# Four of eight copies of turned probabilities given to VectorE, four output weight units loaded into an earlier-freed buffer, and three engine orders rewritten, in a hybrid attention block on eight cores

## The chip, the cores and the metric

The kernel runs as one program on the 8 NeuronCores of one Trainium2 chip. Each core computes 64 of the 512 rows of the output, and no core waits for another. The metric is the device time in microseconds of the slowest core. Engine names are those of the profile: PE is TensorE's matmuls and PEld its weight loads, DVE is VectorE, ACT is ScalarE, POOL is GpSimd, SP is the engine whose queue issues every DMA here.

## The reference

One block of a decoder: adaLN modulation, one input projection, two groups of eight attention heads (a forgetting group, and a group whose keys are picked by an indexer with top-128), gates, one output projection, a gated residual and a final RMSNorm. SEQ is 512 and D_MODEL 1024.

```python
mod = c_act @ w_mod[layer] + b_mod[layer]
shift, scale, gate = jnp.split(mod, 3, axis=-1)
h = _rmsnorm(x, norm_gain[layer]) * (1.0 + scale[:, None, :]) + shift[:, None, :]
proj = h @ w_in[layer]
(q_a, k_a, v_a, f_logit, g_a, q_b, k_b, v_b, q_i, k_i, w_i, g_b) = jnp.split(proj, IN_SPLITS, axis=-1)
log_f = jax.nn.log_sigmoid((f_logit + b_forget[layer]).astype(jnp.float32))
y_a = fox_attention(q_a, k_a, v_a, log_f) * jax.nn.silu(g_a)      # softmax(qk/8 + cumulated log_f, causal) v
y_b = dsa_attention(q_b, k_b, v_b, q_i, k_i, w_i) * jax.nn.silu(g_b)   # softmax over the top 128 keys of each query
y = jnp.concatenate([y_a, y_b], axis=-1) @ w_out[layer]
x = x + gate[:, None, :] * y
return _rmsnorm(x, final_gain)
```

## The kernel before

**Weights as units.** All weights come as 45 units of 128x1024 float32 (512 KB). A unit is used as a high part and a low part, both in the format float32r: ACT rounds it (`split_hi`, L440), DVE or POOL subtracts (`split_lo`, L717 on DVE, L417 on POOL; `BY_VECTOR` says which units are DVE's), and PE multiplies by both. Units 0 to 7 are `first` and the keys, 8 to 28 projections of queries and values and the last keys (`k7`, unit 28), 29 to 36 the gates `ga` and `gb`, 37 to 44 the output projection. Eight more loads (`gate_t`) feed the eight `gate_sum` of DVE (L711), which reduce a 128x1024 tile with `c_act`.

**The ring.** `raw` has eight slots. The SP queue loads them in the order of `RING`, and each load waits until the unit eight places before it is used (`s_used`, counted by PE) or summed (`s_gs`, counted by DVE). Units 37 to 40 (`LATE`) are not in the ring. They have tiles of their own, `raw_late`, laid over `h_lo` in the kernel before, and so they are loaded once `k7`, the last reader of `h_lo`, is used. Their high parts, `w_hi_late`, lie in the second half of the modulation buffer `mod_in`, over the place of `idx_acc`.

**Stages of a core.** PE first projects the keys (L1068, L1076), then alternates between `own_unit(n, m)` (the core's own rows, L1100), `value_tile(hv, m, j)` (L1133) and, last, `key_part` (L1150). Between these lie small pieces: index scores, `logits(m)` for a couple of pairs (L1185, L1190), `transposes(p)` of the probabilities of pair p (L1201), `values(p)` (L1217), `own_transpose` (L1116), `gate_rows` (L1263), and at the end `out_pair` and `out_part` (L1236).

**A pair of heads.** For each of eight pairs p: `logits` on PE, `mask_logits` on DVE (L817), `soft` on ACT (L538), `invert` on DVE (L822, L824), `transposes` on PE into bank 6, `probs_copy` from that bank to `pt` (L545, on ACT), `values` on PE. `probs` and `pt` have two buffers, so `transposes(p)` waits for copy p-1 and `mask_logits(p)` for the transposes of p-2. The mask of pairs 4 to 7 needs the 16 rounds of top-k on DVE (`topk_round`), then `selected` (L879, L881) and ACT's `mask_copy` (L573).

**Order.** Each engine executes its instructions in the order in which the calls are written out. Nothing schedules them at run time: an instruction that waits holds up all behind it on its engine. `own_unit(2, 0)` waits for four masked logits, `logits(3)` for six, and `values(4)` for the first gate product.

Of the kernel before, what the change touches and what calls it, by code (L numbers as in the profile page):

```python
# [90 lines left out]
def build(nc, c_in, x_in, mod_t, gate_t, w_units, x_own, final_gain, out):  # L91
    ctx = ExitStack()
    with ctx:
# [17 lines left out]
        raw_late = [sb(f"raw_late{n}", [P, D_MODEL], at=a_hl + n * 4 * D_MODEL)[0] for n in range(len(LATE))]  # L111
        lo_late = [sb(f"w_lo_late{n}", [P, D_MODEL], F32R, at=a_hl + n * 4 * D_MODEL)[0] for n in range(len(LATE))]
# [12 lines left out]
        idx_acc, _, _ = sb("idx_acc", [P, SEQ], at=a_m2)  # L125
        hi_late = [sb(f"w_hi_late{n}", [P, D_MODEL], F32R, at=a_m2 + n * 4 * D_MODEL)[0] for n in range(len(LATE))]
# [9 lines left out]
        r_bc, a_r, _ = sb("r_bc", [P, SEQ])  # L136
        fold_f, _, _ = sb("fold_f", [P, HALF], at=a_r)
# [166 lines left out]
        def used(eng, what, part):  # L304
            eng.wait_ge(s_used, W_NO[what, part] + 1)
# [33 lines left out]
        def _(sp):  # L339
# [91 lines left out]
        def _(act):  # L431
            a = nc.scalar

            def split_hi(w):
                loaded(act, "w", w)
                if w in LATE:
                    act.wait_ge(s_if, 1)
                elif w >= HI:
                    act.wait_ge(s_used, hi_was(w) + 1)
                a.activation(hi_of(w), raw_of("w", w), ACT.Copy).then_inc(s_whi, 1)  # L440
# [140 lines left out]
            own_low()  # L581
            keys_copy(0)
            first_copy()
            keys_copy(1)
            keys_copy(2)
            keys_copy(4)
            keys_copy(5)
            index_keys()
            split_hi(13)
            split_hi(14)  # L590
            group_copy(0)
            split_hi(15)
            split_hi(16)
            queries(0)
            keys_copy(6)
            relu(0)
            split_hi(17)
            split_hi(18)
            relu(1)
# [3 lines left out]
            group_copy(1)  # L603
            queries(1)
            split_hi(19)
# [3 lines left out]
            soft(1)  # L609
            values_copy(0, 0)  # L610
            values_copy(0, 1)
            split_hi(22)
            split_hi(23)
            probs_copy(0)
            probs_copy(1)
            soft(2)
            values_copy(0, 2)
            values_copy(0, 3)
# [4 lines left out]
            probs_copy(2)  # L623
# [4 lines left out]
            values_copy(1, 0)  # L628
            split_hi(30)
            split_hi(31)  # L630
            values_copy(1, 1)
            values_copy(1, 2)
            values_copy(1, 3)
            split_hi(32)
            split_hi(33)
            split_hi(34)
            queries(2)
            probs_copy(3)
            keys_copy(7)
            mask_copy()  # L640
            split_hi(35)
            split_hi(36)
            soft(4)
            soft(5)
            group_copy(3)
            split_hi(37)
            split_hi(38)
            split_hi(39)
            split_hi(40)
            probs_copy(4)  # L650
            split_hi(41)
            group_copy(4)
            soft(6)
            gate_tanh(0)
            probs_copy(5)
            y_hi(0)
            soft(7)
            gate_tanh(1)
            split_hi(42)
            probs_copy(6)  # L660
            split_hi(43)
            split_hi(44)
            gate_copy()
            probs_copy(7)
            y_hi(1)
# [17 lines left out]
        def _(dve):  # L683
# [158 lines left out]

            def y_lo(n):
# [44 lines left out]
            selector()  # L888
            split_lo(W_NO["qi", 0])
# [4 lines left out]
            split_lo(W_NO["v0", 1])  # L894
            forget_in()
            weight_columns()
            accumulate(0)
            split_lo(W_NO["qa", 1])
# [5 lines left out]
            slopes()  # L904
            forget()
            group_sum(1)
            score_rows()
            gate_sum(1)
            topk_round(0)
            topk_round(1)  # L910
            topk_round(2)
            mask_logits(0)
            mask_logits(1)
            invert(0)
            split_lo(W_NO["qb", 1])
            invert(1)
            topk_round(3)
            topk_round(4)
            mask_logits(2)
            mask_logits(3)  # L920
            topk_round(5)
            gate_sum(2)
            gate_sum(3)
            gate_sum(4)
            invert(2)
            split_lo(W_NO["qb", 3])
            invert(3)
            split_lo(W_NO["v1", 1])
# [5 lines left out]
            topk_round(10)  # L934
            topk_round(11)
            topk_round(12)
            gate_sum(6)
            gate_sum(7)
# [3 lines left out]
            widen_gate()  # L942
            topk_round(14)
            topk_round(15)
            selected()
# [5 lines left out]
            split_lo(W_NO["gb", 3])  # L951
            invert(5)
            mask_logits(6)
            group_sum(3)
            mask_logits(7)
            group_sum(4)
            gate_mul(0)
            y_gate(0)
            invert(6)
            y_lo(0)  # L960
            split_lo(W_NO["out", 1])
            invert(7)
            split_lo(W_NO["out", 3])
            split_lo(W_NO["out", 5])
            gate_mul(1)
            y_gate(1)
            y_lo(1)
# [39 lines left out]
        def _(pe):  # L1007
# [28 lines left out]
            keep_warm(5)  # L1036
# [232 lines left out]
            own_unit(0, 2)  # L1269
            value_tile(0, 0, 1)  # L1270
            value_tile(0, 0, 0)
            own_unit(0, 3)
            index_weights()
            value_tile(0, 0, 2)
            own_transpose(0)
            value_tile(0, 1, 2)
            index(0)
            value_tile(0, 1, 1)
            index(1)
            value_tile(0, 1, 0)  # L1280
            value_tile(0, 0, 3)
# [5 lines left out]
            index_fold()  # L1287
            value_tile(0, 2, 0)
            own_transpose(1)
            value_tile(0, 2, 2)  # L1290
            value_tile(0, 2, 1)
            value_tile(0, 2, 3)
            logits(0)
            value_tile(0, 3, 0)
            value_tile(0, 3, 1)
            value_tile(0, 3, 2)
            value_tile(0, 3, 3)
            transposes(0)
            logits(1)
            transposes(1)  # L1300
            value_tile(1, 0, 0)
            own_unit(2, 0)
            own_unit(2, 1)
            value_tile(1, 0, 1)
            value_tile(1, 0, 2)
            value_tile(1, 0, 3)
            values(0)
            values(1)
            transposes(2)
            own_unit(2, 2)  # L1310
            own_unit(2, 3)
            value_tile(1, 1, 0)
            value_tile(1, 1, 2)
            value_tile(1, 1, 1)
            value_tile(1, 1, 3)
            value_tile(1, 2, 1)
            value_tile(1, 2, 0)
            value_tile(1, 2, 2)
            value_tile(1, 2, 3)
            value_tile(1, 3, 0)  # L1320
# [3 lines left out]
            key_part(0)  # L1324
            key_part(1)
            key_part(2)
            key_part(3)
            own_transpose(2)
            transposes(3)
            logits(2)  # L1330
            own_unit(3, 0)
            own_unit(3, 1)
            values(2)
            own_unit(3, 2)
            own_unit(3, 3)
            logits(3)
            own_unit(4, 0)
            transposes(4)
# [3 lines left out]
            own_transpose(3)  # L1342
            transposes(5)
            values(3)
            gate_rows()
            values(4)
            values(5)
            own_transpose(4)
            out_pair(0)
            transposes(6)  # L1350
            transposes(7)
            values(6)
            out_pair(1)
            out_pair(2)
            out_pair(3)
            values(7)
# [82 lines left out]
```

## Time and profile before

| | us |
|---|---|
| median of 3 runs | 179.37 |
| lowest and highest | 177.93, 181.53 |
| the profiled execution | 178.82 |
| span of its slowest core (core 1) | 177.0 |
| spans of its eight cores | 171.8 to 177.0 |

The span goes from a core's first instruction to its last. The profiled execution's time is 1.8 us more than its longest span. Unless another core is named, rows are those of core 1. A row of a timeline has start, duration, engine, line, operation, tiles, shapes and count, and in brackets how long the engine was idle before it and what released it.

### The profile page before, as it was taken

Reading aid. Unit: us, or ns where it says so; the run is one execution under the profiler, and the core shown is the slowest. Engines: PE = TensorE matmul, PEld = TensorE weight load, DVE = VectorE, ACT = ScalarE, POOL = GpSimd, SP = SyncE. Lnnn points to the kernel's source line nnn. Section 1 sums busy time; section 2 is a strip of 40 time slices with the busy share of each in tenths; the row PEclk is TensorE's granted clock in tenths of the full one; section 3 lists DMA queues with packets and bytes.
Section 4 is the critical chain, followed back from the end, with each engine's and each line's share of the span. In section 5 each row is a group of like instructions: output and inputs, shape, how many; then the busy total and the mean of one; then the engine's idle time right before and its main releaser. Section 6 shows DMA issues by size and latency. Waiting matters only on the chain.

```text
span 177.0 us, 2462 instructions; the slowest of 8 cores (171.8 to 177.0 us)
## 1 busy us (share of the span) xinstructions
PE 164.4 (93%) x888; PEld 128.4 (73%) x888; DVE 142.4 (80%) x234; ACT 103.8 (59%) x153; POOL 58.0 (33%) x41
## 2 busy tenths in 40 slices
PE   7989999999999999999999999999999989868950
PEld 4679987888888888857666868888888556656840
DVE  0456699999999994738998989999999999587472
ACT  2573445555544969669537956323586388689140
POOL 6600000000000060645009090055699146644411
PEclk9998799999999999999999999999999999999995
DMA  4999999999999428830897552999777399950001
GB/s 103 224 346 246 339 345 323 323 347 326 333 338 320 160 93 194 280 121 0 212 270 265 205 197 103 305 293 282 269 214 237 116 270 283 352 169 4 0 0 59
DMA packets 10253, 39.25 MB, mean 222 GB/s; under 512 B 1153, under 2 KB 1153, under 8 KB 9346
## 3 DMA queue, kind: packets, MB, share of 16 engines
q1 hardware_dynamic: 10242, 39.10, 69.8%
q8 instruction: 7, 0.11, 0.3%
q14 instruction: 4, 0.03, 0.0%
HBM read 38.83 MB, written 0.26 MB: 221 GB/s over the span
## 4 chain that ended last, share of the span: by engine, by line
PE 74%; DMA 12%; ACT 4%; DVE 3%; issue 3%; SPq 1%; POOL 0%; POOLq 0%; ACTq 0%; DVEq 0%
PE bank L1133 25%; PE bank L1068 19%; DMA raw<-w_units 7%; PE bank L1100 7%; DMA x_all<-x_in 5%; PE bank L1236 4%; PE bank L1076 3%; PE bank L1150 3%; PE bank L1217 2%; PE bank L1201 2%; PE bank L1190 2%; PE bank L1013 2%; DVE mod_in L700 1%; PE bank L1165 1%; PE bank L1031 1%
## 5 line engine op out<-in xcount | busy, mean ns | idle before, releaser
L417 POOL TENSOR_TENSOR w_lo<-raw,w_hi 128x1024 fp32r<-128x1024 f32 (+1 forms) x18 | 45.9, 2561 | 105.9 <-ACT w_hi L440 105.9
L440 ACT ACTIVATE w_hi<-raw 128x1024 fp32r<-128x1024 f32 x40 | 41.0, 1054 | 17.6 <-DMA raw<-w_units 17.5
L717 DVE TENSOR_TENSOR w_lo<-raw,w_hi 128x1024 fp32r<-128x1024 f32 (+1 forms) x24 | 28.6, 1206 | 3.5 <-ACT w_hi L440 2.7
L1133 PE MATMUL bank<-w_lo,h_hi 128*128 128x512 f32 x64 | 25.8, 404 | 0.0
L1133 PE MATMUL bank<-w_hi,h_hi 128*128 128x512 f32 x64 | 25.0, 390 | 0.0
L1133 PE MATMUL bank<-w_hi,h_lo 128*128 128x512 f32 x64 | 24.9, 390 | 0.0
L700 DVE CUSTOM_DVE_ANT_0 mod_in<-mod_in,c_act,x_all 128x1024 f32<-128x1024 f32 x16 | 20.0, 1280 | 0.3 <-DMA mod_in<-mod_t 0.3
L1100 PE MATMUL bank<-w_lo,h_hi 128*128 128x512 f32 x40 | 16.1, 403 | 0.0
L1133 PEld LDWEIGHTS bank<-w_lo,h_hi 128*128 128x128 f32 x64 | 12.0, 187 | 5.4 <-issue 2.4
L1100 PE MATMUL bank<-w_hi,h_hi 128*128 128x512 f32 x40 | 15.6, 391 | 0.0
L472 ACT ACTIVATE h_hi<-x_all,mod_c 128x512 fp32r<-128x512 f32 x8 | 6.5, 817 | 15.4 <-DVE mod_c L705 14.5
L1013 PE MATMUL bank<-ones 128*128 128x128 f32 x74 | 12.8, 339 | 1.8 <-POOL ones L393 1.0
L1068 PE MATMUL bank<-h_hi,w_hi 128*128 128x512 f32 x56 | 14.1, 394 | 0.3 <-ACT h_hi L472 0.2
L1013 PEld LDWEIGHTS bank<-ones 128*128 128x128 f32 x74 | 11.7, 245 | 3.5 <-issue 1.5
L1133 PEld LDWEIGHTS bank<-w_hi,h_hi 128*128 128x128 f32 x64 | 12.0, 188 | 2.6
L1068 PE MATMUL bank<-h_hi,w_lo 128*128 128x512 f32 x56 | 13.8, 389 | 0.0
L1068 PE MATMUL bank<-h_lo,w_hi 128*128 128x512 f32 x56 | 13.8, 389 | 0.0
L711 DVE CUSTOM_DVE_ANT_0 raw<-raw,c_act,x_all 128x1024 f32<-128x1024 f32 x8 | 13.6, 1727 | 0.2 <-DMA raw<-gate_t 0.2
L1133 PEld LDWEIGHTS bank<-w_hi,h_lo 128*128 128x128 f32 x64 | 12.0, 188 | 2.3
L1068 PEld LDWEIGHTS bank<-h_hi,w_hi 128*128 128x128 f32 x56 | 10.4, 188 | 3.0 <-ACT h_hi L472 0.9
L1068 PEld LDWEIGHTS bank<-h_lo,w_hi 128*128 128x128 f32 x56 | 10.5, 188 | 2.2
L1068 PEld LDWEIGHTS bank<-h_hi,w_lo 128*128 128x128 f32 x56 | 10.5, 188 | 2.2
(159 smaller groups left out, 282.7 us busy)
## 6 DMA issues: line engine op xcount, KB each, us to landing
raw<-w_units SPq DMA_DIRECT2D x40, 512.0 KB, 8.2
mod_in<-mod_t SPq DMA_DIRECT2D x7, 1024.0 KB, 15.4
raw<-gate_t SPq DMA_DIRECT2D x8, 512.0 KB, 5.9
raw_late<-w_units SPq DMA_DIRECT2D x4, 512.0 KB, 8.8
x_all<-x_in SPq DMA_DIRECT2D x2, 512.0 KB, 8.0
mod_in<-mod_t SPq DMA_DIRECT2D x2, 512.0 KB, 11.1
x_all<-x_in SPq DMA_DIRECT2D x1, 544.0 KB, 5.6
x_all<-x_in SPq DMA_DIRECT2D x2, 256.0 KB, 9.2
```

Of the source, the lines that this page charges most:

```text
L417: g.tensor_tensor(lo_of(w)[:, c], raw_of("w", w)[:, c], hi_of(w)[:, c].bitcast(F32), ALU.subtract)\
L440: a.activation(hi_of(w), raw_of("w", w), ACT.Copy).then_inc(s_whi, 1)
L472: a.activation(h_hi[:, k, 0:SEQ], xt[:, k, :], ACT.Identity, scale=mod_c[:, 2, k:k + 1], bias=mod_c[:, 0, k:k + 1]).then_inc(s_hhi, 1)
L700: v.tensor_tensor_reduce(m, m, c_act[:, :], 0.5, sm[:, b:b + 1], ALU.mult, ALU.add, mod_c[:, which, k:k + 1]).then_inc(s_mm, 1)
L711: v.tensor_tensor_reduce(m, m, c_act[:, :], 0.5, sm[:, S_GATE + n:S_GATE + n + 1], ALU.mult, ALU.add, gate_c[:, n:n + 1]).then_inc(s_gs, 1)
L717: v.tensor_tensor(lo_of(w)[:, c], raw_of("w", w)[:, c], hi_of(w)[:, c].bitcast(F32), ALU.subtract)\
L1013: t_.matmul(bank[b][:, 0:P], ones[:, :], ones[:, :], start=True, stop=True)
L1068: ins = t_.matmul(bank[t][:, :], w[:, t * P:(t + 1) * P], h[:, k, 0:SEQ], start=(k == 0 and n == 0), stop=False)
L1076: ins = t_.matmul(bank[t][:, :], w[:, t * P:(t + 1) * P], h[:, k, 0:SEQ], start=False, stop=(n == 2))
L1100: ins = t_.matmul(bank[pj_bank[n]][:, :], h_hi[:, kk, OWN_AT:SEQ + OWN], src[:, k * SEQ:(k + 1) * SEQ], start=(kk == 0 and i == 0), stop=( ...
L1133: ins = t_.matmul(bank[j][:, :], h[:, kk, j * P:(j + 1) * P], src[:, k * SEQ:(k + 1) * SEQ], start=(kk == 0 and n == 0), stop=(kk == KC - ...
L1236: ins = t_.matmul(bank[b][:, 0:width], y_t[:, p, :], src[:, c0:c0 + width], start=(p == 0 and n == 0), stop=(p == PAIRS - 1 and n == 1))
```

## The change

1. `probs_copy(4)` to `probs_copy(7)` become VectorE's `tensor_copy` instead of ScalarE's activation. The first four stay on ScalarE.
2. `raw_late` and `lo_late` move to the second half of the modulation buffer, `hi_late` moves over `h_lo`, and `idx_acc` gets memory of its own. The four loads are now issued behind gate load 0, and wait for all 16 sums over the modulation weights, which end before 60 us. The high parts of the four units now wait for `k7`.
3. The written orders of ACT, DVE and PE are new. One warm-up matmul of five near the start is dropped.

```diff
-        raw_late = [sb(f"raw_late{n}", [P, D_MODEL], at=a_hl + n * 4 * D_MODEL)[0] for n in range(len(LATE))]
-        lo_late = [sb(f"w_lo_late{n}", [P, D_MODEL], F32R, at=a_hl + n * 4 * D_MODEL)[0] for n in range(len(LATE))]
+        hi_late = [sb(f"w_hi_late{n}", [P, D_MODEL], F32R, at=a_hl + n * 4 * D_MODEL)[0] for n in range(len(LATE))]
...
-        idx_acc, _, _ = sb("idx_acc", [P, SEQ], at=a_m2)
-        hi_late = [sb(f"w_hi_late{n}", [P, D_MODEL], F32R, at=a_m2 + n * 4 * D_MODEL)[0] for n in range(len(LATE))]
+        raw_late = [sb(f"raw_late{n}", [P, D_MODEL], at=a_m2 + n * 4 * D_MODEL)[0] for n in range(len(LATE))]
+        lo_late = [sb(f"w_lo_late{n}", [P, D_MODEL], F32R, at=a_m2 + n * 4 * D_MODEL)[0] for n in range(len(LATE))]
...
+        idx_acc, _, _ = sb("idx_acc", [P, SEQ])
...
-                if e == RING_AT["w", LATE.stop]:
-
-                    used(sp, "k7", 0)
+                load_unit(e)
+                if e == RING_AT["g", 0]:
+
+                    sp.wait_ge(s_mm, 2 * KC)
                     for n, w in enumerate(LATE):
                         sp.dma_start(raw_late[n][:, :], w_units[w]).then_inc(s_rawl[n], 16)
-                load_unit(e)
...
                 if w in LATE:
-                    act.wait_ge(s_if, 1)
+                    used(act, "k7", 0)
...
+            def probs_copy(p):
+                dve.wait_ge(s_tr, p + 1)
+                if p >= 2:
+                    dve.wait_ge(s_pv, p - 1)
+                v.tensor_copy(pt[:, p % 2, :], bank[T_BANK][:, :]).then_inc(s_pt, 1)
...
-            gate_sum(1)
...
+            gate_sum(2)
+            mask_logits(2)
+            gate_sum(3)
+            mask_logits(3)
...
-            keep_warm(5)
+            keep_warm(4)
```

Engine ACT, from the softmax of pairs 4 and 5 on, in the kernel before. `w_hi_late0` to `w_hi_late3` are the high parts of units 37 to 40, `qrow` is a copy of an own-rows group, `g_th` a gate's tanh.

```order
L538 ACTIVATE probs_96,p_sum_118<-probs_96,l_min_117 128x512 x2
L525 ACTIVATE qrow_93<-bank4 64x512
L440 ACTIVATE w_hi_late0_71<-raw_late0_52 128x1024
L440 ACTIVATE w_hi_late1_72<-raw_late1_53 128x1024
L440 ACTIVATE w_hi_late2_73<-raw_late2_54 128x1024
L440 ACTIVATE w_hi_late3_74<-raw_late3_55 128x1024
L545 ACTIVATE pt_98<-bank6 128x512
L440 ACTIVATE w_hi_78<-raw_76 128x1024
L525 ACTIVATE qrow_93<-bank1 64x512
L538 ACTIVATE probs_96,p_sum_118<-probs_96,l_min_117 128x512
L562 ACTIVATE g_th_102<-bank4 128x256
L545 ACTIVATE pt_98<-bank6 128x512
```

The same stretch in the changed kernel.

```order
L538 ACTIVATE probs_96,p_sum_118<-probs_96,l_min_117 128x512 x2
L440 ACTIVATE w_hi_late0_52<-raw_late0_66 128x1024
L525 ACTIVATE qrow_93<-bank4 64x512
L440 ACTIVATE w_hi_late1_53<-raw_late1_67 128x1024
L440 ACTIVATE w_hi_late2_54<-raw_late2_68 128x1024
L538 ACTIVATE probs_96,p_sum_118<-probs_96,l_min_117 128x512
L440 ACTIVATE w_hi_late3_55<-raw_late3_69 128x1024
L562 ACTIVATE g_th_102<-bank4 128x256
L440 ACTIVATE w_hi_77<-raw_75 128x1024
L538 ACTIVATE probs_96,p_sum_118<-probs_96,l_min_117 128x512
L525 ACTIVATE qrow_93<-bank1 64x512
```

The copies to `pt` have left the row; the softmax of pair 6 now stands between the third and the fourth late unit.

Engine DVE, where those copies went, in the changed kernel: from the first `invert` behind the top-k mask to the second copy.

```order
L820 TENSOR_SCALAR probs_96<-probs_96,p_rec_119 128x512
L713 TENSOR_TENSOR w_lo_76<-raw_75,w_hi_77 128x1024
L843 COPY pt_98<-bank6 128x512
L799 TENSOR_TENSOR qrow_93<-bank4,qrow_93 64x512
L813 ISA probs_96,l_min_117<-bank5,tri_89 128x512
L813 ISA l_min_117 128x1
L818 RECIPROCAL p_rec_119<-p_sum_118 128x1
L820 TENSOR_SCALAR probs_96<-probs_96,p_rec_119 128x512
```

Behind the copy, which waits for PE's `transposes(4)`, stand the sum of own-rows group 3 (`qrow`), the mask of pair 6 and the `invert` of pair 5.

Engine DVE, at the masks of pairs 2 and 3 (into `probs` from banks 5 and 4), in the kernel before.

```order
L817 ISA probs_96,l_min_117<-bank5,tri_89 128x512
L817 ISA l_min_117 128x1
L817 ISA probs_96,l_min_117<-bank4,tri_89 128x512
L817 ISA l_min_117 128x1
L807 MAX top8_120<-score_91 64x8
```

And in the changed kernel.

```order
L707 ISA raw_75,gate_c_110<-raw_75,c_act_74,x_all_56 128x1024
L707 ISA gate_c_110 128x1
L813 ISA probs_96,l_min_117<-bank5,tri_89 128x512
L813 ISA l_min_117 128x1
L707 ISA raw_75,gate_c_110<-raw_75,c_act_74,x_all_56 128x1024
L707 ISA gate_c_110 128x1
L813 ISA probs_96,l_min_117<-bank4,tri_89 128x512
```

A `gate_sum` now stands between the two masks, and PE's `own_unit(2, 0)` waits for the second of them.

## Rows read from the trace of the kernel before

**Rows 1.** The page: busy time by engine; the chain's shares
```profile
PE 164.4 (93%) x888; PEld 128.4 (73%) x888; DVE 142.4 (80%) x234; ACT 103.8 (59%) x153; POOL 58.0 (33%) x41
...
PE 74%; DMA 12%; ACT 4%; DVE 3%; issue 3%; SPq 1%; POOL 0%; POOLq 0%; ACTq 0%; DVEq 0%
```
**Rows 2.** Spans and granted clock of two cores
```profile
core 4: 177.0 us, clock 0.981
core 5: 171.8 us, clock 0.988
```
**Rows 3.** The chain of core 4, then of core 5: key parts
```profile
132.91 5.45 PE bank L1150 x24
...
130.02 5.44 PE bank L1150 x24
```
**Rows 4.** Waits of PE, core 4, 134 to 172 us: total, times, longest
```profile
PE bank L1201 <- ACT pt L545: 2.6, 2, 1.9
...
PE bank L1217 <- ACT pt L545: 0.4, 1, 0.4
PE bank L1263 <- DVE l_min L817: 0.4, 1, 0.4
```
**Rows 5.** The same of core 5
```profile
PE bank L1201 <- ACT pt L545: 0.8, 1, 0.8
```
**Rows 6.** Timeline of ACT, core 4
```profile
151.93 1.06 ACT L440 ACTIVATE w_hi_late<-raw_late 128x1024 fp32r<-128x1024 f32 x1 [1.65 <-DMA raw_late<-w_units]
153.01 0.60 ACT L545 ACTIVATE pt<-bank 128x512 f32<-128x512 f32 x1
```
**Rows 7.** Timeline of SP: DMA issues
```profile
72.16 0.33 SPq L359 DMA_DIRECT2D raw<-gate_t  x1
83.03 0.33 SPq L359 DMA_DIRECT2D raw<-w_units  x1
...
137.93 3.08 SPq L379 DMA_DIRECT2D raw_late<-w_units  x4
```
**Rows 8.** The page: what the DMAs moved in 40 slices of 4.4 us
```profile
GB/s 103 224 346 246 339 345 323 323 347 326 333 338 320 160 93 194 280 121 0 212 270 265 205 197 103 305 293 282 269 214 237 116 270 283 352 169 4 0 0 59
```
**Rows 9.** Timelines of DVE and POOL: gate sums, unit splits, the mask
```profile
114.44 1.28 DVE L711 CUSTOM_DVE_ANT_0 raw<-raw,c_act,x_all 128x1024 f32<-128x1024 f32 x1
...
128.72 3.42 DVE L711 CUSTOM_DVE_ANT_0 raw<-raw,c_act,x_all 128x1024 f32<-128x1024 f32 x1
...
141.40 0.68 DVE L881 TENSOR_TENSOR tri<-score,tri 64x512 f32<-64x512 f32 x1
...
125.30 9.11 POOL L417 TENSOR_TENSOR w_lo<-raw,w_hi 128x1024 fp32r<-128x1024 f32 x3 [1.45 <-ACT w_hi L440]
```
**Rows 10.** Timelines of DVE and POOL: normalising, mask, PSUM reads
```profile
148.13 2.73 DVE L824 TENSOR_SCALAR probs<-probs,p_rec 128x512 f32<-128x512 f32 x1
150.78 0.68 DVE L817 CUSTOM_DVE_ANT_0 probs<-bank,tri 128x512 f32<-128x512 f32 x1
...
159.42 0.49 DVE L824 TENSOR_SCALAR probs<-probs,p_rec 128x512 f32<-128x512 f32 x1
...
78.05 0.75 DVE L865 TENSOR_SCALAR idx_acc<-bank,w_col 128x512 f32<-128x512 f32 x1 [3.91 <-ACT bank L534]
...
148.17 4.92 POOL L417 TENSOR_TENSOR w_lo_late<-raw_late,w_hi_late 128x1024 fp32r<-128x1024 f32 x2 [1.57 <-ACT w_hi_late L440]
```
**Rows 11.** The tile `pt`: ScalarE's copies, ns min/median/max, first and last start
```profile
L545 ACT ACTIVATE pt<-bank x8: 579/597/601, 102.9 to 162.9; 128x512 f32<-128x512 f32 x8
```
**Rows 12.** The chain of core 1: start, us, what
```profile
72.47 1.60 PE bank L1133 x6
...
106.35 1.82 PE bank L1100 x8
```
**Rows 13.** Busy time of each engine, core 1, 142 to 163 us
```profile
142.00:163.00 21.00, 17.11 (x161) 12.67 (x160) 17.50 (x30) 17.92 (x29) 11.30 (x5) 1.00 0.74 222
```

More of the change, by code:

```diff
@@ L934, in _ @@
             topk_round(10)
+            gate_sum(6)
             topk_round(11)
             topk_round(12)
-            gate_sum(6)
-            gate_sum(7)
             group_sum(2)
@@ L941, in _ @@
             split_lo(W_NO["ga", 1])
-            widen_gate()
+            gate_sum(7)
             topk_round(14)
             topk_round(15)
+            widen_gate()
             selected()
@@ L1269, in _ @@
             own_unit(0, 2)
+            value_tile(0, 0, 2)
             value_tile(0, 0, 1)
+            own_unit(0, 3)
             value_tile(0, 0, 0)
-            own_unit(0, 3)
+            own_transpose(0)
             index_weights()
-            value_tile(0, 0, 2)
-            own_transpose(0)
-            value_tile(0, 1, 2)
[L1277 to L1281, printed above, removed]
+            value_tile(0, 0, 3)
+            index(0)
+            value_tile(0, 1, 0)
+            index(1)
+            value_tile(0, 1, 1)
+            value_tile(0, 1, 2)
+            index_fold()
             value_tile(0, 1, 3)
@@ L1286, in _ @@
             own_unit(1, 3)
-            index_fold()
-            value_tile(0, 2, 0)
-            own_transpose(1)
             value_tile(0, 2, 2)
             value_tile(0, 2, 1)
+            own_transpose(1)
+            value_tile(0, 2, 0)
+            logits(0)
             value_tile(0, 2, 3)
-            logits(0)
             value_tile(0, 3, 0)
+            logits(1)
             value_tile(0, 3, 1)
+            transposes(0)
             value_tile(0, 3, 2)
+            transposes(1)
             value_tile(0, 3, 3)
[L1298 to L1301, printed above, removed]
             own_unit(2, 0)
             own_unit(2, 1)
+            values(0)
+            value_tile(1, 0, 0)
             value_tile(1, 0, 1)
@@ L1306, in _ @@
             value_tile(1, 0, 3)
-            values(0)
-            values(1)
-            transposes(2)
             own_unit(2, 2)
             own_unit(2, 3)
+            value_tile(1, 1, 1)
+            value_tile(1, 1, 2)
             value_tile(1, 1, 0)
-            value_tile(1, 1, 2)
-            value_tile(1, 1, 1)
             value_tile(1, 1, 3)
-            value_tile(1, 2, 1)
             value_tile(1, 2, 0)
             value_tile(1, 2, 2)
+            value_tile(1, 3, 0)
+            value_tile(1, 2, 1)
             value_tile(1, 2, 3)
-            value_tile(1, 3, 0)
+            key_part(0)
             value_tile(1, 3, 1)
@@ L1323, in _ @@
             value_tile(1, 3, 3)
-            key_part(0)
+            own_transpose(2)
             key_part(1)
             key_part(2)
+            transposes(2)
             key_part(3)
-            own_transpose(2)
+            own_unit(3, 0)
+            values(1)
             transposes(3)
             logits(2)
-            own_unit(3, 0)
+            values(2)
+            values(3)
             own_unit(3, 1)
-            values(2)
             own_unit(3, 2)
             own_unit(3, 3)
+            transposes(4)
             logits(3)
             own_unit(4, 0)
-            transposes(4)
+            own_transpose(3)
+            transposes(5)
             own_unit(4, 1)
@@ L1341, in _ @@
             own_unit(4, 3)
[L1342 to L1345, printed above, removed]
             values(4)
             values(5)
+            transposes(6)
+            gate_rows()
+            out_pair(0)
             own_transpose(4)
-            out_pair(0)
-            transposes(6)
             transposes(7)
@@ L1353, in _ @@
             out_pair(1)
+            values(7)
             out_pair(2)
             out_pair(3)
-            values(7)
             for p, i in [(p, i) for i in range(3) for p in range(4, PAIRS)]:
```

107 lines of the change are left out of this document (52 added, 55 removed).

## The prediction, made before the changed kernel was run

> **What bounds the kernel now.** I read the page first: PE is busy 93% of the span and makes 74% of the chain that ended last, DVE is busy 80%, ACT 59% [rows 1]. So PE's work sets the time, and a change that leaves that work alone can win only what PE waits. The cores come next: core 4 reaches 177.0 us, as core 1 does, while core 5 needs 171.8 [rows 2]. At its key parts core 4 starts 2.89 us behind core 5 (132.91 against 130.02) [rows 3]; that lag is older than anything edited here and stays. The rest of the 5.2 us, 2.3 us, is lost after the key parts. The waits of PE say where. Core 4 waits 3.4 us there (2.6 + 0.4 + 0.4), mostly for copies into `pt` [rows 4], core 5 only 1.2 us: 0.8, and a last row that reads as core 4's last, 0.4 [rows 4, 5]. ACT's timeline gives the reason: on core 4 ACT sits 1.65 us until the last late unit lands and only then, at 153.01, copies pair 4 [rows 6]. The four late loads go out at 137.93 in one burst, ahead of units 41 to 44 [rows 7]. The slices of 4.4 us around there move up to 352 GB/s, while those from 75 to 84 us move 121 and 0 [rows 8].
>
> **The change, part by part.**
>
> *Early loads.* 2 MB behind gate load 0, which goes out at 72.16 [rows 7]. At the 323 to 352 GB/s of the full slices [rows 8] they need 6.0 to 6.5 us, and the slices that follow are nearly empty; the next ring load, unit 19, waited for its slot until 83.03 us anyway [rows 7]. Four issues at 0.8 us each (3.08 for four) [rows 7] hold up nothing on SP. Cost nothing; the cover is the empty stretch, and without it unit 19 would be later by at most those 6.5 us, which it has before its value tile. What it brings: units 41 to 44 no longer stand behind 2 MB, so ACT stops waiting for DMA in the tail. Rounding the late units now waits for `k7`, used by 138 us in either kernel; they are rounded after that anyway.
>
> *Copies of pairs 4 to 7.* ACT loses 4 x 0.60 = 2.4 us [rows 11]. DVE gains four PSUM reads of 128x512. The trace has no such copy on DVE; its neighbours are 0.68 and 0.75 us, both reading a bank [rows 10]. I take 0.68, so 4 x 0.68 = 2.7 us; upper bound 0.75, or 2.7 each if a copy is held as `invert` was. That hold is visible: L824 takes 0.49 alone and 2.73 when a POOL split begins beside it at 148.17, whereas L817, reading a bank at 150.78 inside the same POOL stretch, keeps 0.68 [rows 10]. L711 does likewise, 1.28 alone and 3.42 inside POOL's 125.30 to 134.41 [rows 9]. I price the copy like L817. The Trainium skill's page "SBUF — State Buffer", section "Who interferes with whom", agrees: copies with both ends in SBUF and instructions with two SBUF inputs lock GpSimd's port pair, one with at most one SBUF input outside the two-port modes does not.
>
> What is queued behind the first copy on DVE: the sum of own-rows group 3, the mask of pair 6, the `invert` of pair 5. PE's `own_transpose(3)` and `transposes(5)` wait for these. PE has an own-rows unit (0.9 us) and `logits(3)` in between, which cover the 0.68 us.
>
> *What goes in the tail.* Core 4, later than the others from the start, is the one to sum on. Its 3.4 us of waits [rows 4] are: 1.9 behind the late unit, gone with the early load; 0.8 and 0.4 for copies in ACT's queue between softmax, gate tanh and unit splits, gone with the move; 0.4 of `gate_rows` for the last mask, gone because it now stands behind `values(4)`, `values(5)` and `transposes(6)`. Sum -3.4.
>
> *The new PE order.* The same pieces, but PE returns from small float32 pieces to the large float32r ones 18 times instead of 15 (counted in the two written orders). Six matmuls take 1.60 us right after a return [rows 12] and 5.45/24 x 6 = 1.36 in a run [rows 3]: 0.24 each, +0.7. `transposes(2)` and `values(1)` move behind the key parts, so these start about 1 us earlier; that is no gain, the pieces follow later.
>
> *New waits.* I walked the new orders by putting the durations of this trace end to end, engine by engine, from the end of the first projection on; times given as near or about below are from that walk. In it PE meets its inputs with little to spare: at the transposes of pairs 4, 5 and 7 DVE's `invert` or copy is ready between 0.5 us before and 0.3 us after PE, and POOL splits run beside three of the inverts. An `invert` held in full costs 2.73 - 0.49 = 2.2 us [rows 10], less a slack of up to 1 us. Bounds 0 and 2 x 2.2 = 4.4; I take 0.9, near the low end, because core 5 in the kernel before has such neighbours and loses 1.2 in all [rows 5]. One fewer warm-up matmul: nothing, PE then waits for other engines.
>
> *Sum.* -3.4 + 0.7 + 0.9 = -1.8 us on the profiled execution: 178.82 - 1.8 = 177.0 us. That execution is 0.3% under the median of the runs shown (179.37), less than they scatter. A difference within 2% is about what a measurement of this kernel cannot tell from none.
>
> **Rivals.**
>
> *R1, the orders fit.* No new waits: -3.4 + 0.7 = -2.7, so 176.1; if the returns cost nothing, 175.4. For it: PE's inputs are ready early in most of my walk. Against: the three tight places. Chance 0.17.
>
> *R2, DVE becomes the bound of the tail.* Between 142 and 163 us DVE is busy 17.50 of 21 us, as much as PE with 17.11 and ACT with 17.92 [rows 13]. With the copies it has 17.5 + 2.7 = 20.2, and a tail shortened by 3.4 leaves 17.6. If DVE cannot begin that stretch earlier, the late-load gain is given back: 178.8. Against it: 17.50 holds the 2.2 us hold, and DVE's stretch begins with `selected`, which ended late on core 1 because L711 was held. Chance 0.15. The Trainium skill's page "Perfetto Trace Analysis", section "Optimizing Scalar/DVE Operations", speaks against the change in this way: it moves work off a saturated DVE onto ScalarE, not toward it. By that rule the result is this rival's.
>
> *R3, slower: the gate sum between two masks.* `own_unit(2, 0)`, at 106.35 in the kernel before [rows 12], waits for the mask of pair 3. Now `gate_sum(3)` stands before that mask, and PE arrives about 1.3 us earlier, since `value_tile(1, 0, 0)` moved behind. The walk has the mask end at 104.9 and PE arrive at 105.0 to 105.3. If the sum starts after POOL has begun unit 22's split, it takes 3.42 rather than 1.28 [rows 9], 2.1 more, and PE stands still for about 2. POOL begins that split near 103.6 and the sum near 102.6, when its load has landed; a load 1 us later decides it. A second hold, of gate sums 6 or 7, would delay `selected`: it ended at 142.08 [rows 9], then `mask_copy` and the copy of pair 3 (0.6 each) make 143.3, and PE wants `values(3)` near 143. One hold gives 177.0 + 2.1 = 179.1, slower than 178.82. Chance 0.20.
>
> *R4, several of these.* Two holds on the path and a DVE-bound tail, 177.0 + 2 x 2.1 + 1.8 = 183. Chance 0.06.
>
> The forecast itself keeps 0.42.
>
> **How the numbers follow.** Likeliest 177.0. Low: R1's 175.4 less 0.6 for a kinder start of the slowest core, 174.8. High: R3's 179.1 plus 1.1, half of a second hold: 180.2. Left out are R4 (0.06) and the fringe of the others. More than 2% faster is under 175.3 to 175.8: half of R1 and a tenth of the forecast and start scatter, 0.18. Slower by over 2%, over 182.4: R4 and a little of R3, 0.08. Within 2%: 0.74.
>
> **What would show it.** After the change ACT has no wait for DMA behind 138 us; the late loads are issued near 72 us and land by 82; DVE's new copies take about 0.68 us; PE's waits behind the key parts fall from 3.4 to about 1 us on the last core, and the last `out_part` ends 1 to 3 us earlier there. The spans of cores 4 and 5 come nearer to each other, by about 1.5 us. It is wrong if PE waits more than 1 us before `own_unit(2, 0)`, before `values(3)`, or for unit 27 or 28, whose loads hang on PE and DVE steps that moved; or if DVE's inverts in the tail take over 2 us on the last core and PE waits for them.

## The result, and the profile after

The changed kernel took 182.87 us in the median of 5 runs (180.79 to 183.72), the kernel before 179.37 us beside it: a ratio of 1.0232, 95% interval 1.0169 to 1.0295. Twelve further runs on another chip gave 1.0134 (1.0093 to 1.0174). It is slower, by 1.3 to 2.3%; 1.3% faster had been forecast. Medians here are of all runs, while the ratios leave out disturbed ones, in which some cores are slower at a lower clock, so a ratio is not always the quotient of the medians beside it, and the bodies of e2, e7 and e9, whose profiled executions are disturbed ones, are not compared.

The page of the profiled execution after (180.79 us, slowest core 2), with the lines that answer to [rows 1] and [rows 8] and the two lines of tenths, 40 slices of 4.5 us, that changed most:

```profile
PE 166.5 (93%) x886; PEld 130.0 (73%) x886; DVE 137.7 (77%) x238; ACT 100.9 (56%) x149; POOL 57.4 (32%) x41
PE   7989999999999999999999999879999999699950
PEclk9999699999999999999999999999999999699995
GB/s 119 222 352 286 345 354 338 338 350 345 328 349 263 56 77 197 315 298 349 40 354 208 234 0 217 361 308 288 238 180 209 191 130 307 164 0 4 0 0 59
...
PE 73%; DMA 10%; DVE 8%; ACT 4%; issue 2%; POOL 0%; POOLq 0%; SPq 0%; DVEq 0%; ACTq 0%
```

The engines' totals barely moved: PE 2.1 us more, DVE and ACT less. DVE's share of the chain went from 3 to 8%, though, and the clock line has a 6 in the 35th slice (152 to 157 us), where the kernel before had a 9:

```profile
PEclk9998799999999999999999999999999999999995
```

In the same slice PE is at 6 as well. The spans answer to [rows 2]:

```profile
core 2: 179.0 us, clock 0.968
...
core 4: 177.3 us, clock 0.976
core 5: 175.3 us, clock 0.979
```

Core 4 gained nothing and core 5, which waited for hardly anything before, lost 3.5 us. So there is a cost that cores with few waits before pay as well. Two waits of PE that the kernel before did not have say which it is (total us, times, longest); first core 2, then one line of core 4, which answers to [rows 4]:

```profile
PE bank L1139 <- DVE w_lo L713: 2.0, 1, 2.0
PE bank L1207 <- DVE probs L820: 1.9, 1, 1.9
...
PE bank L1139 <- DVE w_lo L713: 1.3, 1, 1.3
```

The waits for the copies into `pt`, 2.6 and 0.4 us on core 4 before, are down to 0.2. In their place stand two new ones: before `transposes(5)` for DVE's scaling in `invert(5)` (L820, the old L824), 1.9 us on all eight cores; and before `value_tile(1, 1, 1)` for the low part of unit 25, 0.7 to 2.6 us on six.

**The wait in the tail.** Timelines of DVE and POOL on core 2 (start, us, engine, line, what; in brackets the idle time ahead and who ended it):

```profile
146.74 0.48 DVE L820 TENSOR_SCALAR probs<-probs,p_rec 128x512 f32<-128x512 f32 x1
148.79 0.69 DVE L843 COPY pt<-bank 128x512 f32<-128x512 f32 x1 [0.43 <-PE bank L1207]
151.10 2.46 DVE L820 TENSOR_SCALAR probs<-probs,p_rec 128x512 f32<-128x512 f32 x1
...
150.92 2.35 POOL L417 TENSOR_TENSOR w_lo_late<-raw_late,w_hi_late 128x1024 fp32r<-128x1024 f32 x1 [0.29 <-ACT w_hi_late L440]
```

`invert(4)` scales in 0.48 us. `invert(5)` starts 0.18 us after POOL has begun the split of unit 39 and takes 2.46. DVE's new copy takes 0.69 at 148.79, with a POOL split (148.25 to 150.64) running beside it. In the chain of core 2 (start, us, what) the turns of pair 5 and the twelve matmuls of `own_unit(4, 1)` to `(4, 3)` follow:

```profile
153.61 1.05 PE bank L1207 x4
154.66 3.98 PE bank L1106 x12
```

Core 3, in PE's timeline, had the same wait, and shorter matmuls behind it: 0.23 us from start to start, where the chain's twelve need 0.33 in the mean.

```profile
150.77 0.66 PE L1207 MATMUL bank<-ident,probs 128*128 128x128 f32 x4 [1.87 <-DVE probs L820]
...
151.50 0.39 PE L1106 MATMUL bank<-w_hi,h_hi 128*128 128x512 f32 x1
```

The difference is the clock. Busy time by windows (us, busy and instructions of PE, PEld, DVE, ACT, POOL, granted clock, DMA share, GB/s), core 2, then core 3:

```profile
152.00:154.00 2.00, 0.39 (x2) 0.39 (x3) 1.56 (x1) 1.98 (x3) 1.27 (x1) 0.93 0.99 362
154.00:156.00 2.00, 2.00 (x8) 1.71 (x7) 1.17 (x4) 0.61 (x2) 1.78 (x1) 0.50 0.12 34
156.00:158.00 2.00, 2.00 (x7) 1.55 (x7) 2.00 (x4) 0.34 (x2) 0.60 (x1) 0.71 0.02 4
...
152.00:154.00 2.00, 2.00 (x10) 1.47 (x8) 1.96 (x5) 0.82 (x2) 1.77 (x1) 1.00 0.07 18
```

Behind the wait the granted clock is 0.50, the 1.2 GHz level, until 157 us on core 2, and stays at 1.00, 2.4 GHz, on core 3. From the first matmul of `own_unit(4, 0)` to the first of `out_pair(0)` seven cores need 10.8 us and core 3 needs 9.6: the lower clock costs 1.2 us.

**The wait for unit 25.** The chain of core 2 passes straight through it:

```profile
106.55 8.54 DMA raw<-w_units
115.11 1.07 ACT w_hi L440
116.20 1.24 DVE w_lo L713
117.48 12.58 PE bank L1139 x54
```

The load goes out when `own_unit(2, 0)` has freed a buffer, needs 8.54 us among the loads around it, and PE arrives at 115.5, since `value_tile(1, 1, 1)` now follows `own_unit(2, 3)` directly.

### The profile page after: what moved, and what is told of

It is laid out like the page before. It is cut to its first block, busy times and chain, and to the rows that moved or that the text cites. A ratio compares the mean times of both kernels' runs of the same rounds, so it can differ in the third digit from the quotient of the medians.

```text
span 179.0 us, 2458 instructions; the slowest of 8 cores (174.9 to 179.0 us)
## 1 busy us (share of the span) xinstructions
PE 166.5 (93%) x886; PEld 130.0 (73%) x886; DVE 137.7 (77%) x238; ACT 100.9 (56%) x149; POOL 57.4 (32%) x41
## 4 chain that ended last, share of the span: by engine, by line
PE 73%; DMA 10%; DVE 8%; ACT 4%; issue 2%; POOL 0%; POOLq 0%; SPq 0%; DVEq 0%; ACTq 0%
PE bank L1139 22%; PE bank L1074 18%; PE bank L1106 9%; DMA x_all<-x_in 5%; DMA raw<-w_units 5%; PE bank L1242 3%; PE bank L1156 3%; PE bank L1082 3%; PE bank L1196 2%; PE bank L1207 2%; PE bank L1223 2%; DVE sq L729 2%; DVE probs L820 1%; DVE mod_in L696 1%; PE bank L1019 1%
## 5 line engine op out<-in xcount | busy, mean ns | idle before, releaser
L417 POOL TENSOR_TENSOR w_lo<-raw,w_hi 128x1024 fp32r<-128x1024 f32 (+1 forms) x18 | 45.4, 2531 | 108.8 <-ACT w_hi L440 108.8
L1139 PE MATMUL bank<-w_lo,h_hi 128*128 128x512 f32 x64 | 26.1, 408 | 2.0 <-DVE w_lo L713 2.0
L1139 PE MATMUL bank<-w_hi,h_hi 128*128 128x512 f32 x64 | 25.0, 391 | 0.0
L1106 PE MATMUL bank<-w_lo,h_hi 128*128 128x512 f32 x40 | 16.8, 419 | 0.0
L1106 PE MATMUL bank<-w_hi,h_hi 128*128 128x512 f32 x40 | 16.3, 408 | 0.0
L1019 PE MATMUL bank<-ones 128*128 128x128 f32 x72 | 13.4, 350 | 1.8 <-POOL ones L393 1.0
L803 DVE MAX8 top<-score 64x8 f32<-64x512 f32 x16 | 10.9, 683 | 0.3
```

The source lines that it names most:

```text
L417: g.tensor_tensor(lo_of(w)[:, c], raw_of("w", w)[:, c], hi_of(w)[:, c].bitcast(F32), ALU.subtract)\
L803: v.max(top8[:, :], score[:, :]).then_inc(s_tk, 1)
L1019: t_.matmul(bank[b][:, 0:P], ones[:, :], ones[:, :], start=True, stop=True)
L1106: ins = t_.matmul(bank[pj_bank[n]][:, :], h_hi[:, kk, OWN_AT:SEQ + OWN], src[:, k * SEQ:(k + 1) * SEQ], start=(kk == 0 and i == 0), stop=( ...
L1139: ins = t_.matmul(bank[j][:, :], h[:, kk, j * P:(j + 1) * P], src[:, k * SEQ:(k + 1) * SEQ], start=(kk == 0 and n == 0), stop=(kk == KC - ...
```

## The experiments

Theory A: the two parts named in the change are harmless or good by themselves, and the orders written around them cost the time, through one held `invert`, the clock behind it, and value units asked for too early. Against it: B, DVE has no room for the copies; C, the early loads take bandwidth from the ring; D, the stage of the second value units is bound by the bandwidth of its loads, so that a unit brought forward puts back the next. Each kernel was run in 5 rounds. The ratio is to the kernel before beside it; "body" is worked out from the timelines, from the first matmul of `own_unit(0, 0)` to PE's last, as mean and range over the cores.

| kernel | ratio (95% interval) | body, us |
|---|---|---|
| before | 1 | 105.3 (103.9 to 107.0) |
| changed, first chip | 1.0232 (1.0169 to 1.0295) | 107.9 (107.1 to 109.1) |
| changed, again (e9) | 1.0134 (1.0093 to 1.0174) | not compared |
| before + early loads (e1) | 0.9846 (0.98 to 0.9891) | 104.8 (103.9 to 105.7) |
| before + copies on DVE (e2) | 1.0082 (1.0036 to 1.0129) | not compared |
| changed, `invert(5)` earlier (e3) | 0.9927 (0.989 to 0.9964) | 105.2 (103.6 to 107.2) |
| changed, warm matmuls (e4) | 1.0061 (1.0019 to 1.0104) | 107.4 (106.2 to 109.4) |
| changed, unit 25 earlier (e5) | 1.0071 (1.0029 to 1.0114) | 107.4 (106.4 to 108.3) |
| changed, e3 and e5 (e6) | 0.9939 (0.9889 to 0.9988) | 104.7 (103.7 to 106.5) |
| e6, copies on ACT (e7) | 0.9984 (0.9932 to 1.0037) | not compared |
| e1, turns of pair 6 earlier (e8) | 0.9835 (0.9772 to 0.9899) | 103.8 (103.5 to 104.9) |
| changed, split of 39 later (e10) | 0.9998 (0.9963 to 1.0033) | 105.4 (103.8 to 107.6) |
| e1 + copies, gates first (e11) | 0.9952 (0.9921 to 0.9983) | 105.1 (104.8 to 106.5) |
| e8, copy of pair 6 earlier (e12) | 0.9767 (0.9713 to 0.9821) | 103.6 (103.1 to 104.2) |

**Early loads alone (e1_loads).** The kernel before with the change's memory plan, SP order and the wait of `split_hi`:

```diff
                 load_unit(e)
+                if e == RING_AT["g", 0]:
+                    sp.wait_ge(s_mm, 2 * KC)
+                    for n, w in enumerate(LATE):
+                        sp.dma_start(raw_late[n][:, :], w_units[w]).then_inc(s_rawl[n], 16)
```

> The kernel before with one part of the change alone: the first four output units are loaded right behind gate unit 0 into the second half of the modulation buffer, their rounded parts go where the low part of the hidden state was, and the index accumulator has memory of its own; all orders stay those of before. Theory A (the named parts of the change are harmless, its new orders cost the time): the late-unit wait of ScalarE (1.65 us on core 4) goes and nothing comes in its place, so about 178 us, 1 to 2 below the kernel before. Rival C (the early loads take 2 MB of bandwidth and room in the queue from the units behind them, and that is the cost): TensorE waits for a unit between 72 and 118 us by 1 us or more and the time is 181 us or more.

Measured: 176.58 us, 1.5% faster. PE's waits on core 4 behind 134 us, to be read against [rows 4]:

```profile
PE bank L1201 <- ACT pt L545: 0.8, 1, 0.8
PE bank L1116 <- DVE qrow L803: 0.4, 1, 0.4
PE bank L1263 <- DVE l_min L817: 0.4, 1, 0.4
```

The 1.9 us behind the late unit are gone, and between 72 and 118 us the longest wait on any core is 0.2. C falls. The gain, 2.8 us, is more than the 1 to 2 expected; the body shows 0.5 in the mean and 1.3 on the slowest core, and the rest I can't place.

**Copies alone (e2_copies).** The kernel before, the four copies on DVE behind `mask_logits(6)`, `mask_logits(7)`, `invert(7)` and the split of unit 40:

```diff
             split_lo(W_NO["out", 3])
+            probs_copy(7)
             split_lo(W_NO["out", 5])
             gate_mul(1)
```

> The kernel before with the other part alone: VectorE copies the turned probabilities of pairs 4 to 7, behind the masking of pair 6, the masking of pair 7, the inverse of pair 7 and the split of unit 40; all else stays in the order of before. Theory A: the copies take 0.7 us each where ScalarE took 0.6, VectorE has room, and the time is 178 to 181 us. Rival B (VectorE has no room in the tail: four copies of 0.7 us push its splits and gates later): 182 us or more, with TensorE waiting over 2 us for VectorE between 150 and 170 us.

Measured: 0.8% slower. DVE, then PE's waits, on core 3:

```profile
157.23 0.69 DVE L843 COPY pt<-bank 128x512 f32<-128x512 f32 x1
157.83 2.82 DVE L713 TENSOR_TENSOR w_lo<-raw,w_hi 128x1024 fp32r<-128x1024 f32 x1
160.57 0.41 DVE L824 SCALAR_TENSOR_TENSOR g_t<-g_th,bank 128x256 f32<-128x256 f32 x1
...
PE bank L1242 <- DVE y_t L848: 1.2, 1, 1.2
PE bank L1207 <- DVE pt L843: 0.9, 1, 0.9
```

The copy is not held. It pushes the split of unit 42 beside a POOL split; that takes 2.82 us instead of 1.22, and gate and low part behind it come 1.2 us late. By its ratio the time is 180.8 us, at the top of A's band. The 2.1 us of waits in the two rows are as B has them, but 0.8 us of them stood ahead of the same turns in the kernel before, where ACT made the copy. So what is new is mostly the 1.2 us behind the held split, and it belongs to this place of the copies.

**The held `invert` (e3_inv5, e10_act39).** The change had moved both ends of this wait. On PE the turns of pair 5 now come ahead of `own_unit(4, 1)` to `(4, 3)` and no longer behind them, and on DVE `invert(5)` stands behind a copy, a sum and a mask. Two ways out, one in DVE's order, one in ACT's:

```diff
 # e3, DVE
             invert(4)
+            invert(5)
             split_lo(W_NO["gb", 3])
 ...
-            invert(5)
 # e10, ACT
-            split_hi(39)
             soft(6)
+            split_hi(39)
             split_hi(40)
```

> The changed kernel with one instruction pair moved in VectorE's order: the inverse of pair 5 stands right behind that of pair 4, ahead of the split of unit 36, where GpSimd is between two splits. Theory A: its scaling takes 0.5 us instead of 2.46, the wait of 1.85 us ahead of the turns of pair 5 goes, and with it the fall of the granted clock behind it (about 1.2 us in the last own group), so about 180 us, 3 below the changed kernel. Rival B (VectorE's added work as a whole): only the place of the wait changes, and the time stays at 182 to 183.5 us.

> The changed kernel with ScalarE's rounding of unit 39 moved behind its exponential of pair 6; VectorE's order is as in the change. GpSimd's split of unit 39 then begins about 1 us later. If that split is what holds the inverse of pair 5: the scaling takes 0.5 us at its old place, the wait of 1.85 us goes, and the time falls by 2 to 3.5 us below the changed kernel, unless the split now holds the inverse of pair 6. If something else stretches it (its operands, ScalarE's traffic): the scaling keeps 2.46 us and the time stays.

Measured: e3 0.9927, so 2.0% under the change's 1.0134; e10 0.9998, 1.3% under it. DVE in e3, core 1, then DVE and PE in e10, core 0:

```profile
144.35 0.48 DVE L820 TENSOR_SCALAR probs<-probs,p_rec 128x512 f32<-128x512 f32 x1
```

```profile
147.29 0.49 DVE L820 TENSOR_SCALAR probs<-probs,p_rec 128x512 f32<-128x512 f32 x1
149.48 2.27 DVE L820 TENSOR_SCALAR probs<-probs,p_rec 128x512 f32<-128x512 f32 x1
...
149.06 2.41 POOL L417 TENSOR_TENSOR w_lo_late<-raw_late,w_hi_late 128x1024 fp32r<-128x1024 f32 x1 [2.25 <-ACT w_hi_late L440]
...
152.23 1.20 PE L1223 MATMUL bank<-pt,vv 128*64 128x64 f32 x32 [0.93 <-DVE g_t L824]
```

In e3 `invert(5)` takes 0.48 to 0.49 on all eight cores, PE's wait and the fall of the clock behind it are gone, and `own_unit(4, 0)` to `out_pair(0)` shrinks from 10.8 to 7.3 us on seven cores: 1.9 of wait, 1.2 of clock, the rest small. In e10 DVE's order is that of the change. With POOL's split begun later, `invert(5)` takes 0.49 at its old place on all eight cores, and the hold of 2.27 strikes `invert(6)`, where it costs 0.93. That names the cause: the POOL split beside it, not DVE's load.

**The clock (e4_warm).** The changed kernel, PE kept at work in the wait:

```diff
             own_transpose(3)
+            keep_warm(8, 0)
             transposes(5)
```

> The changed kernel with eight 128x128 matmuls of ones into the bank of the last key tile, ahead of the turns of pair 5: TensorE works through most of the wait of 1.85 us, which stays. If the wait is what makes the granted clock fall to half: the matmuls of own_unit(4, 1) to own_unit(4, 3) start every 0.23 us again, and the time is about 1 us below the changed kernel. If the clock falls there for another reason, the time is that of the changed kernel or up to 0.3 us above it.

Measured: 1.0061, 0.7% under the change's 1.0134, with intervals that overlap. PE on core 3:

```profile
151.81 2.05 PE L1019 MATMUL bank<-ones 128*128 128x128 f32 x16
153.75 0.66 PE L1207 MATMUL bank<-ident,probs 128*128 128x128 f32 x4
154.16 0.47 PE L1106 MATMUL bank<-w_lo,h_hi 128*128 128x512 f32 x1
```

`invert(5)` takes 2.48 us there and is held on four more cores (2.47 to 2.49); on cores 2, 4 and 7 it takes 0.49 to 0.63, but the turns of pair 5 stand behind the 2.05 us of dummy matmuls there too. All eight cores keep the granted clock at 1.00 from 148 to 160 us and need 9.6 to 10.0 us from `own_unit(4, 0)` to `out_pair(0)` instead of 10.8. So it is the idle PE that lets the clock fall here, and a fall costs 1.2 us.

**Unit 25 (e5_u25, e6_both).**

```diff
-               W_NO["qb", 3]: [4],
-               W_NO["v1", 1]: [5], ...
+               W_NO["v1", 1]: [4, 5], ...
```

> The changed kernel with the load of unit 25 one place earlier in the queue, ahead of gate unit 4 instead of behind it; it then takes the buffer of gate unit 1, summed long before, and not that of unit 20. Theory A: the unit lands about 3 us earlier, TensorE's wait of 0.7 to 2.6 us ahead of value_tile(1, 1, 1) goes on every core, and nothing else changes: about 181.5 us, 1 to 2 below the changed kernel. Rival D (bandwidth bounds this stage, so that a unit brought forward puts back the next): the wait moves to a unit behind it, 26 to 28, and the time is 182.5 to 183.5 us.

> The changed kernel with both mends: the inverse of pair 5 ahead of the split of unit 36, and unit 25 loaded ahead of gate unit 4. Theory A: both waits go and the granted clock stays at full speed in the tail; 176.5 to 177.5 us, below the kernel before by 1 to 1.5%. Rival B (VectorE's added work): not under 178 us.

Measured: e5 1.0071, e6 0.9939 (e3, without this step, 0.9927). PE's waits between 100 and 165 us in e5, core 0, then in e6, core 7:

```profile
PE bank L1207 <- DVE probs L820: 2.1, 1, 2.1
PE bank L1139 <- POOL w_lo L417: 1.1, 1, 1.1
```

```profile
PE bank L1139 <- POOL w_lo L417: 3.2, 2, 1.9
```

The wait for unit 25 is gone on every core and another, for one of the units 26 to 28, stands in its place: PE's waits in this stage have a mean of 1.4 us in the change, 1.1 in e5, 1.7 in e3 and 1.6 in e6. So the wait moves, as D says, and e6 misses its expectation. But e5's time is below D's band, and bandwidth by itself is not the bound. On core 2 of the change the DMAs move nothing from 103 to 106 us, while the queue waits for buffers that PE's value tiles free (95 to 115 us):

```profile
103.00:106.00 3.00, 3.00 (x17) 2.48 (x16) 2.96 (x9) 3.00 (x6) 1.97 (x1) 1.00 0.00 0
...
SPq L359 <- PE bank L1139: 19.2, 3, 7.4
```

Once the buffer is free and the load issued, a unit needs 7.5 us (e5, core 0) to 9.6 us (e6, core 7) to land. With the change's order PE wants it sooner than that; in e1, with the order of before, PE waits 0.2 us at most. Which of the two, the late buffer or the crowded load, is worth more was not tested. On cores 0, 5 and 7 of e3 the granted clock fell to 0.50 behind such a wait, which adds to its price.

**The copies in the mended order (e7_act) and in a better place of the old one (e11_copies2).** e7 is e6 with the copies on ACT, behind `group_copy(3)`, `gate_tanh(0)`, `y_hi(0)` and `gate_tanh(1)`. e11 is e1 with the copies on DVE:

```diff
 # e11, DVE, behind mask_logits(7)
+            probs_copy(5)
+            gate_mul(0)
             group_sum(4)
 ...
             split_lo(W_NO["out", 3])
+            gate_mul(1)
+            probs_copy(7)
+            y_gate(1)
+            y_lo(1)
             split_lo(W_NO["out", 5])
```

> The changed kernel with both mends and the four copies back on ScalarE, behind its copy of own group 3, the first gate tanh, the first rounding of y and the second gate tanh. Against the kernel with both mends it prices the move to VectorE alone. Theory A (the move is worth little either way in this order): the same within 0.7 us. Rival E (the move is what makes this order fit, since ScalarE's splits are in the way of its copies): slower by 1 us or more, with TensorE waiting for the copies of pairs 4 to 7.

> The kernel before with early loads and the four copies on VectorE, now with VectorE's two gate steps ahead of the long work: the first gate product ahead of the sum of own group 4, the second ahead of the copy of pair 7, and the split of unit 42 behind the low part of y. It is to be read against early loads alone (0.9846). Theory A: what the copies cost in the old order (0.8%) was their place ahead of the gate steps; without that the time is within 0.7 us of early loads alone, 176 to 177.3 us. Rival B (VectorE has no room): 178.5 us or more, with waits of 1 us and more on VectorE on most cores.

Measured: e7 0.9984 against e6's 0.9939, intervals that overlap; the tail piece from `own_unit(4, 0)` to `out_pair(0)` takes 7.8 instead of 7.3 us on every core, so in this piece of the change's order DVE is the better place by 0.5 us; that the whole time follows is not shown. e11 0.9952 against 0.9846 for early loads alone: in the old order ACT is better by 1%, even with the gates first. PE's waits in e11, core 3, and the split that is held once more:

```profile
PE bank L1207 <- DVE pt L843: 0.9, 1, 0.9
PE bank L1269 <- DVE l_min L813: 0.4, 1, 0.4
PE bank L1242 <- DVE w_lo L713: 0.2, 1, 0.2
...
158.79 2.30 DVE L713 TENSOR_TENSOR w_lo<-raw,w_hi 128x1024 fp32r<-128x1024 f32 x1
```

On the cores that wait least these waits are 0.3 us more than in e1; in the mean over the cores both kernels wait 1.7 us. The shortest body of each is 104.8 against 103.9, of which 0.7 us lie behind the turns of pair 7, around the held split. The bodies differ by only 0.3 us in the mean, so most of the 1% is not placed.

**The change once more (e9_after).**

> The changed kernel once more, beside the same runs of the kernel before as the other three, to have its ratio on the chip of these experiments. Theory A: 1.015 to 1.025, with the inverse of pair 5 held for over 2 us on every core, and the last own group at the lower clock level on most.

Measured: 1.0134, just under the expected band. The hold was there on seven cores. On core 3 `invert(5)` began ahead of the split of unit 39, and the tail piece took 7.5 us instead of 10.8:

```profile
148.92 0.61 DVE L820 TENSOR_SCALAR probs<-probs,p_rec 128x512 f32<-128x512 f32 x1
```

**Faster than both (e8_turn, e12_turn2).** e1 with two more steps; the first on PE, the second on ACT:

```diff
 # e8, PE
+            transposes(6)
             out_pair(0)
-            transposes(6)
             transposes(7)
 # e12, ACT, on top of e8
+            probs_copy(6)
             split_hi(42)
-            probs_copy(6)
```

> The kernel before with the early loads, and the turns of pair 6 ahead of out_pair(0) in TensorE's order, so that ScalarE's copy of pair 6 lies beside out_pair(0). What is left of TensorE's waits in the tail with early loads is 0.8 us between the turns of pairs 6 and 7 on every core, and 0.3 to 1 us in all at two or three other places. If the 0.8 us goes and nothing is late in its place: 0.7 us below the kernel with early loads alone, about 175.8 us. If the copy or the inverse of pair 6 is late instead, the same 176.6 us.

> The kernel with early loads and the turns of pair 6 ahead of out_pair(0), and in ScalarE's order the copy of pair 6 ahead of the rounding of unit 42 instead of behind it. TensorE's wait of 0.48 us ahead of the turns of pair 7 falls to 0.1 or nothing, and unit 42 is not asked for before out pair 5: 0.3 to 0.4 us less than without this step, about 175.2 us, a ratio of 0.98. If the second gate tanh or the split of 42 becomes late instead, the same as without it.

Measured: e8 0.9835, e12 0.9767: 175.09 us, 2.3% under the kernel before and 3.6% under the changed one on the same chip. The intervals of e1, e8 and e12 overlap; the bodies are 104.8, 103.8 and 103.6 us, so the first step is worth about 1 us and the second is hardly told from none. PE's waits on core 5 of e12 between 100 and 165 us:

```profile
PE bank L1363 <- ACT fin_junk L680: 1.9, 1, 1.9
PE bank L1263 <- DVE l_min L817: 0.4, 1, 0.4
```

Between the turns of pairs 6 and 7 nothing is left to wait for.

## Why the prediction was wrong

- *PE's work sets the time; win only what it waits.* Right, and it was PE's new waits that decided.
- *Early loads cost nothing and end ACT's wait for the late units.* Right. They went out at 73 us in 2.08 us for four, ACT has no wait for a late unit, and by themselves they are worth 1.5%.
- *A copy takes 0.68 us and is not held.* Right: 0.68 to 0.69 in every kernel. What I didn't price is what it pushes: in the old order a split behind it fell beside POOL's and was held (e2, e11). Those kernels are 0.8% slower than the kernel before and 1.1% slower than e1; the hold is seen in both, but how much of the 1.1% it makes is open.
- *3.4 us of waits go.* Right on core 4, where 0.2 is left. Cores like core 5 had only 1.2 us to lose, and over the cores some 2.2 us went in the mean.
- *Returns, +0.7.* Too high. Less their waits the bodies of e6, with the new order, and of e1, with the old one, have means of 100.7 and 100.9 us, so the three more returns cost nothing that shows. The 0.24 came from one kind of return: in the chain of core 2 after the change six large matmuls take 1.58 us behind `logits` (at 100.35) and 1.39 behind the turns of a pair (at 102.37).
- *New waits, 0.9 us of bounds 0 to 4.4.* **This is the step that failed.** The working named the place, the transposes of pair 5, and the price, 2.2 us less the slack. It then took 0.9 "because core 5 in the kernel before has such neighbours and loses 1.2 in all". That row is of another order. There core 5 had no hold on `invert(5)` at all, and even core 1, which had the full one (148.13 to 150.86, [rows 10]), was ready 1.6 us before the turns. `invert(5)` on core 5, then those turns on core 1:

```profile
143.30 0.49 DVE L824 TENSOR_SCALAR probs<-probs,p_rec 128x512 f32<-128x512 f32 x1
...
152.50 0.66 PE L1201 MATMUL bank<-ident,probs 128*128 128x128 f32 x4
```

  In the new order nearly nothing of that slack is left: the hold is 2.0 us (2.46 less 0.49), and PE waits 1.9 of it on every core. The other new wait has a mean of 1.4 us, for units 25 to 28, of which only 27 and 28 were listed as a danger. Together 3.3 in place of 0.9. One of the signs named for being wrong, an `invert` of over 2 us in the tail that PE waits for, is what came.
- *What was missing.* No term for the clock: 1.2 us behind the wait, on seven cores of eight, 1.0 in the mean. With it the sum is -2.2 + 1.9 + 1.4 + 1.0 = +2.1 us. The body grew by 2.5 in the mean (107.86 against 105.35), so some 0.4 us are not placed; the median time grew by 2.8 and 3.5 us on the two chips.
- *The rivals.* R3's place was wrong: `gate_sum(3)` took 1.28 us at 103.13, begun before POOL's next split, and the mask of pair 3 ended at 105.0 on core 2, in time. Its mechanism, one POOL hold that PE meets, is what happened, nearly 50 us later. R2 was wrong for the change: between 142 and 163 us DVE is busy 15.32 of 21 us on core 2, and e10 takes most of the cost away without taking work off DVE. Its rule of moving work toward ScalarE, from the Trainium skill's page "Perfetto Trace Analysis", section "Optimizing Scalar/DVE Operations", agrees with the old order (e11 against e1, 1%); in the change's order the tail piece went the other way (e6 against e7, 0.5 us).
- *What stays open.* Why early loads gain more in the time than in the profiled body, and why the waits of the value stage differ so between cores of one run (0.7 to 3.2 us in e6).

## What to carry to other kernels

An edit that frees the path brings its new order along, and the order must be priced by itself: for each instruction that another engine can hold, write down who runs beside it now and how early it is ready for the one that waits, and take the full hold unless a row of the new order shows slack. A wait of PE costs more than its length once the clock falls behind it; where it can't be removed, eight dummy matmuls in it gave back about 1 us here. Try the parts apart: one part of this change is 1.5% faster alone, and with two steps moved beside it 2.3%.

## What the runs showed of the hardware

- Waits of one length, with and without a fall of the clock. Behind the 1.86 us wait the granted clock fell to 0.50 on seven of eight cores in the change, and on five of eight in e5, with the same instructions around it on all of them. At the value tiles, waits of 1.8 to 2.6 us left it at 1.00 on cores 1, 2 and 6 of the change, and one of 2.1 us on core 2 of e3; waits of 1.9, 2.0 and 2.8 us on cores 5, 0 and 7 of e3 were followed by a granted clock of 0.50 and matmuls of 0.63 us instead of 0.39.
- What a POOL split holds on DVE, and what not: a scaling of 128x512 with its ends in SBUF takes up to 2.73 us instead of 0.49, a split of 128x1024 with two SBUF inputs 2.30 to 2.82 instead of 1.22; a copy of 128x512 out of a bank keeps its 0.68 to 0.69. A held scaling ends about 0.3 us behind the end of the POOL split beside it, whenever it began (core 2 of the change: 153.56 against 153.27 after 2.46 us, 156.88 against 156.60 after 1.28), so the hold is as long as what is left of the split. POOL pays as well: two splits in e3 took 5.44 us where one takes 2.4. The Trainium skill's page "SBUF — State Buffer", section "Who interferes with whom", tells these apart in the same way, by the number of SBUF inputs and the two-port modes.
